# Modulation blocks 5 to 7, the position adds and the order of some stores in a diffusion backbone on eight cores

### What is the reference?

```python
def modulate(x, g, shift, scale):
    return rms_norm(x, g) * (1 + scale) + shift
...
def swiglu(x, w_gate, w_up, w_down):
    return (jax.nn.silu(x @ w_gate) * (x @ w_up)) @ w_down
...
def rg_lru(x, h0, w_r, b_r, w_i, b_i, lam, reverse):
    ...
    r = jax.nn.sigmoid(jnp.einsum('bthi,hij->bthj', xh, w_r).reshape(B, T, D_RNN) + b_r)
    i = jax.nn.sigmoid(jnp.einsum('bthi,hij->bthj', xh, w_i).reshape(B, T, D_RNN) + b_i)
    ...
    a_cum, b_cum = lax.associative_scan(_lru_combine, (a, bx), reverse=reverse, axis=1)
...
def mixer(h, h0_f, h0_b, p):
    z = h @ p['w_in']  # (B, T, IN_COLS)
    xr, gr, u, v, ga, gb = jnp.split(z, IN_SPLITS, axis=-1)
    xr = centred_dwconv(xr, p['conv_w'], p['conv_b'])
    hf = rg_lru(xr, h0_f, ..., False)
    hb = rg_lru(xr, h0_b, ..., True)
    y_rnn = jax.nn.gelu(gr) * (hf + hb)
    y_g = chunk_gmlp(jax.nn.gelu(u), jax.nn.gelu(v), p['gmlp_norm'], p['w_s'], p['b_s'])
    merged = jax.nn.sigmoid(ga) * (y_rnn @ p['w_br']) + jax.nn.sigmoid(gb) * (y_g @ p['w_bg'])
    return merged @ p['w_out'], hf[:, -1], hb[:, 0]
...
def trunk_layer(x, cond, h0_f, h0_b, p):
    m = (jax.nn.silu(cond) @ p['w_mod'] + p['b_mod']).reshape(cond.shape[0], N_MOD, 1, D_MODEL)
    sh1, sc1, g1 = m[:, 0], m[:, 1], m[:, 2]
    sh2, sc2, g2 = m[:, 3], m[:, 4], m[:, 5]
    sh3, sc3, g3 = m[:, 6], m[:, 7], m[:, 8]
    x = x + 0.5 * g1 * swiglu(modulate(x, p['norm1'], sh1, sc1), ...)
    y, hf, hb = mixer(modulate(x, p['norm2'], sh2, sc2), h0_f, h0_b, p)
    x = x + g2 * y
    x = x + 0.5 * g3 * swiglu(modulate(x, p['norm3'], sh3, sc3), ...)
    return x, hf, hb
...
    xc = x_prompt                      # context first, scans start at zero
...
    xs = x_sample + grid_pos_embed(x_sample.shape[1], x_sample.dtype)[None]
```

### What was edited?

Blocks 5, 6 and 7 are computed as six halves, each with one weight piece and its own PSUM bank, at steps 8, 12, 18, 22, 26 and 30 of the context mixers; their casts and those of the pieces f2 and wo are issued by GpSimd there, by one table. The casts of the pieces wv, wu and f1 stand at other steps of the loop. The position adds go from GpSimd to VectorE, one per step where there were two. In the loop the squares of the next tile follow two steps later, its norm one step later, and the product y of a context unit comes one step after its backward scan. The forward scans of latent tiles 0 and 1 are stored by ScalarE's queue in place of GpSimd's, and the TH tile that such a scan read is free once the scan is over. In SyncE's list the store of the tile sxm and that of shm stand ahead of the wu loads and the larger moves. In the stage of tile 3 the norm of context tile 9 comes two steps after that of tile 8. In tile 7's backward stage the store of the tile stands at step 5 and the load that follows it at step 11.

The diff, with line numbers of the old and new program:

```diff
@@ -238,6 +238,9 @@
+        def hfq(t):
+            return aq if t < 2 else pq
+
         def stage(t, d):
@@ -315,13 +318,13 @@
                ("gu1", 7), ("gu1", 8), ("gu1", 9), ("mod", 8), ("mod", 9), ("gu1", 10)] + [("wd1", m) for m in range(8)]
-        t_ahead = (16, 26, 34, 36, 54, 56, 65, 67)
-        t_zu = (8, 13, 18, 23, 28, 32, 38, 43, 48, 52, 57, 63, 68, 73, 78, 82)
-        t_zmod = (19, 55, 86)
+        t_ahead = (14, 18, 34, 37, 44, 47, 62, 65)
+        t_zu = (8, 13, 18, 23, 28, 32, 38, 43, 48, 52, 57, 63, 68, 73, 77, 81)
+        t_modm = (8, 12, 18, 22, 26, 30)
         t_mcv = (7, 9, 10, 15, 17, 18, 19, 21, 22, 23, 24, 25, 27, 28, 29, 30)
         t_mga = (10, 12, 14, 17, 20, 21, 22, 24, 25, 26, 27, 28, 30, 31, 32, 33)
-        t_mex = (14, 19, 22, 24, 26, 28, 31, 33)
-        t_msc = (17, 18, 20, 21, 23, 24, 25, 26, 27, 28, 29, 30, 32, 33, 35, 36)
+        t_mex = (16, 19, 22, 24, 26, 28, 31, 33)
+        t_msc = (18, 19, 20, 21, 23, 24, 25, 26, 27, 28, 29, 30, 32, 33, 35, 36)
         t_fcv = (7, 9, 12, 14, 17, 19, 22, 23)
@@ -334,9 +337,9 @@
         ZU = {(8 + i % 2, i // 2): b for i, b in enumerate(t_zu)}
-        ZCV, ZGA, ZIX, ZEX, ZSF, ZSB = ({b + k: u for u, b in ZU.items()} for k in (0, 3, 4, 5, 6, 7))
+        ZCV, ZGA, ZIX, ZEX, ZSF, ZSB, ZY = ({b + k: u for u, b in ZU.items()} for k in (0, 3, 4, 5, 6, 7, 8))
         AHEAD = dict(zip(t_ahead, (("wv", 0), ("wv", 1), ("wu", 0), ("wu", 1), ("f1", 0), ("f1", 1), ("f1", 2), ("f1", 3))))
-        ZMOD = {s: 5 + i for i, s in enumerate(t_zmod)}
+        MODM = {s: (5 + i // 2, i % 2) for i, s in enumerate(t_modm)}
         MU = [(t, c) for t in (0, 1) for c in range(8)]
@@ -346,6 +349,8 @@
         BHF = [{s: c for c, s in enumerate(x)} for x in (t_bhf, t_bhf0)]
+        M_CAST = {0: ("mod", 10), 8: ("mod", 11), 9: ("mod", 12), 16: ("mod", 13), 22: ("mod", 14), 23: ("f2", 0), 25: ("f2", 1),
+                  26: ("mod", 15), 27: ("f2", 2), 29: ("f2", 3), 30: ("wo", 0), 31: ("wo", 1)}
         P1H = [((kind, i, "c"), q) for kind, i in P1P for q in (0, 1)]
@@ -393,6 +398,15 @@
                 ins.then_inc(*pe.did("mod", i))
+
+            def modh(i, h):
+                b = fill(("mh", i, h), "ve", "mh", i, h, 1)
+                x = piece(("mod", 2 * i + h, "c"), "pq", ("pe", "mh", i, h))
+                for m in range(4):
+                    for kc in range(8):
+                        ins = e.matmul(b[:, m * 2:m * 2 + 2], lhsT=x[:, kc * 512 + m * 128:kc * 512 + (m + 1) * 128],
+                                       rhs=SB2[:, kc, :], start=kc == 0, stop=kc == 7)
+                ins.then_inc(*pe.did("mh", i, h))
@@ -634,15 +648,13 @@
                     ns(2, t - 1)
-                if s == 23:
+                if s == 24:
                     ns(1, t + 1)
...
                         gr(9, c, ps, XM)
-                if z in ZMOD:
-                    mod(ZMOD[z], "pq")
                 if z in ZCV:
@@ -674,6 +686,8 @@
                     mix(9, g - 2)
+                if s in MODM:
+                    modh(*MODM[s])
                 if g in (0, 4):
@@ -696,11 +712,9 @@
                     if s == 2:
-                        if t == 3:
-                            ns(3, 8)
-                            ns(3, 9)
-                        else:
-                            ns(2, t - 1)
+                        ns(*((3, 8) if t == 3 else (2, t - 1)))
+                    if s == 4 and t == 3:
+                        ns(3, 9)
                     if s == 24 and t < 7:
@@ -885,8 +899,10 @@
                     if was:
-                        if stage(t, d) in "MF":
-                            q.wait_ge(*pq.by("hf", was[0], was[1]))
+                        if stage(t, d) in "MF" and nm == "TI":
+                            q.wait_ge(*hfq(was[0]).by("hf", was[0], was[1]))
+                        elif stage(t, d) in "MF":
+                            q.wait_ge(*ve.by("sc", was[0], was[1], 0))
                         else:
@@ -1010,7 +1026,7 @@
                             for m in (2 * j - 20, 2 * j - 19):
-                                sq(1, 0, m, X2, ("po", "pos", 0, 0, m))
+                                sq(1, 0, m, X2, ("ve", "pos", 0, 0, m))
                         if 18 <= j < 22:
@@ -1028,8 +1044,8 @@
                     rs(2, 9)
-                if 12 <= s < 20:
-                    sq(1, t + 1, s - 12, xf(t + 1), ("po", "pos", t + 1, 0, s - 12))
+                if 14 <= s < 22:
+                    sq(1, t + 1, s - 14, xf(t + 1), ("ve", "pos", t + 1, 0, s - 14))
                 if 25 <= s < 29:
@@ -1064,6 +1080,12 @@
             def mconv(s):
+                if s - 1 in MSC:
+                    t, c = MSC[s - 1]
+                    a, n, s0 = win(t)
+                    q.wait_ge(*ve.by("sc", t, c, 0))
+                    q.wait_ge(*aq.turn())
+                    e.dma_start(out=HFS[c][:, a:a + n], in_=jb("TI", t, c, 0)[0][:, s0:s0 + n]).then_inc(*aq.did("hf", t, c))
                 if s - 1 in MCV:
@@ -1117,11 +1139,9 @@
                     if s == 2:
-                        if t == 3:
-                            rs(3, 8)
-                            rs(3, 9)
-                        else:
-                            rs(2, p)
+                        rs(*((3, 8) if t == 3 else (2, p)))
+                    if s == 4 and t == 3:
+                        rs(3, 9)
                     if 3 <= s < (7 if t == 3 else 5):
@@ -1130,7 +1150,7 @@
                     if 12 <= s < 20 and t < 7:
-                        sq(1, t + 1, s - 12, XG[(t + 1) % 2], ("po", "pos", t + 1, 0, s - 12))
+                        sq(1, t + 1, s - 12, XG[(t + 1) % 2], ("ve", "pos", t + 1, 0, s - 12))
                     if s == 25 and t < 7:
@@ -1324,6 +1344,20 @@
+            def modh(i, h):
+                b = bank("mh", i, h)
+                k, r = i // 3, 8 * i + 4 * h
+                for c in range(2):
+                    tt(MOD[:, c, r:r + 4], b[:, 0:8].rearrange("p (r c) -> p r c", c=2)[:, :, c], VT[:, R_BMOD + r:R_BMOD + r + 4], ALU.add, "mh", i, h, c)
+                if h == 0:
+                    return
+                for c in range(2):
+                    q.wait_ge(*ve.by("mh", i, h, c))
+                    if i % 3 == 1:
+                        stt(NS[:, c, k, :], MOD[:, c, 8 * i:8 * i + 8], 1.0, VT[:, R_N1 + 8 * k:R_N1 + 8 * k + 8], ALU.add, ALU.mult, "ms", i, c)
+                    elif i % 3 == 2:
+                        ts(GH[:, c, k, :], MOD[:, c, 8 * i:8 * i + 8], 0.5, None, ALU.mult, None, "ms", i, c)
+
             def h(w, t, j, *free):
@@ -1379,6 +1413,16 @@
                 stt(x[:, m, :], x[:, m, :], vt(R_NF + m), RS[rsr.at(("f", t))][:], ALU.mult, ALU.mult, "fy", t, m)
+
+            def pos(t, again, m, x, *key):
+                q.wait_ge(*sp.by(*key))
+                q.wait_ge(*ac.by("sin"))
+                v = x[:, m, :].rearrange("p (a b) -> p a b", b=64)
+                if m < 4:
+                    tab = TAB[:, m, 8 * t:8 * t + 8].unsqueeze(2).broadcast_to([128, 8, 64])
+                else:
+                    tab = TAB[:, m - 4, :].unsqueeze(1).broadcast_to([128, 8, 64])
+                tt(v, v, tab, ALU.add, "pos", t, again, m)
@@ -1647,6 +1691,9 @@
                         h(1, t, 2 * i)
+                    if i in (4, 5):
+                        for m in range(4 * i - 16, 4 * i - 12):
+                            pos(0, 0, m, X2, "x", 0)
                     if 9 <= i < 11:
@@ -1675,13 +1722,13 @@
                         ap(2, u, m, xf(u))
-                if s == 22:
+                if 14 <= s < 22:
+                    pos(t + 1, 0, s - 14, xf(t + 1), "x", t + 1)
+                if s == 23:
                     ab(1, t + 1)
...
                         ap(1, t + 1, m, xf(t + 1))
-                if z in ZMOD:
-                    mod(ZMOD[z])
                 if z in ZCV:
@@ -1700,7 +1747,8 @@
                     sc(*ZSB[z], 1)
-                    y(*ZSB[z])
+                if z in ZY:
+                    y(*ZY[z])
@@ -1722,6 +1770,8 @@
                     rv(8 + s % 2, s // 2)
+                if s - 1 in MODM:
+                    modh(*MODM[s - 1])
                 if s in MCV:
@@ -1744,7 +1794,7 @@
                 for s in range(30):
-                    if s == 0:
+                    if s == (3 if t == 3 else 0):
                         ab(*((3, 9) if t == 3 else (2, p)))
@@ -1753,6 +1803,10 @@
                                 ap(2, p, m, xf(p))
+                    if 12 <= s < 20 and t < 7:
+                        pos(t + 1, 0, s - 12, XG[(t + 1) % 2], "x", t + 1)
+                    if 15 <= s < 23 and t == 3:
+                        pos(3, 1, s - 15, XG[1], "xr", 3)
                     if s == 23 and t < 7:
@@ -1765,7 +1819,7 @@
                     else:
-                        down(1, t, s - NJ, xf(t), *([("po", "pos", 3, 1, s - NJ)] if t == 3 else []))
+                        down(1, t, s - NJ, xf(t), *([("ve", "pos", 3, 1, s - NJ)] if t == 3 else []))
```

(53 more changed lines are left out.)

### What does the profiler show before the change?

How to read it: one execution, slowest core, us unless ns; L and a number is a source line. 1 busy time by engine, 2 the same in 40 slices (tenths; PEclk the granted TensorE clock), 3 DMA queues, 4 the chain that set the end, 5 groups by cost and what they waited for, 6 DMA issues and landing times.

```text
span 3865.6 us, 54869 instructions; the slowest of 8 cores (3830.5 to 3865.6 us)
## 1 busy us (share of the span) xinstructions
PE 3721.8 (96%) x17769; PEld 1698.2 (44%) x17769; DVE 2049.6 (53%) x3127; ACT 1877.4 (49%) x2897; POOL 627.0 (16%) x649
## 2 busy tenths in 40 slices
PE   5999998999999999999999999999999999999999
PEld 2444433444444444444444444444444444444445
DVE  4542775676575766663644454544445444544532
ACT  5124665566556666654642534436264453634431
POOL 1211242311222222110020011110111101011010
PEclk9999998999999999999999999999999999999999
DMA  9978778656688666668565645555554555546543
GB/s 310 297 220 237 177 180 193 167 196 158 206 255 254 216 207 228 223 178 222 128 204 197 228 159 210 179 191 191 192 200 164 190 190 188 212 158 221 175 155 131
DMA packets 129926, 772.06 MB, mean 200 GB/s; under 512 B 15632, under 2 KB 18864, under 8 KB 68656
## 3 DMA queue, kind: packets, MB, share of 16 engines
q1 hardware_dynamic: 89696, 629.84, 48.6%
q0 software_dynamic: 22672, 107.25, 12.5%
q10 hardware_dynamic: 17280, 31.46, 2.7%
HBM read 683.27 MB, written 141.58 MB: 213 GB/s over the span
## 4 chain that ended last, share of the span: by engine, by line
PE 85%; DMA 5%; DVE 4%; issue 2%; ACT 2%; POOL 1%; DVEq 0%; ACTq 0%; SPq 0%; POOLq 0%
PE PS L421 34%; PE PS L375 29%; PE PS L459 18%; PE PS L559 3%; PE PS L468 1%; DMA STQ<-w_gu 1%; DMA EWX<-s_wx 1%; DMA WR<-s_gu 1%; DMA WR<-s_wd 1%; ACT L815 1%; DMA XG<-xin 0%; DMA XG<-XA 0%; PE PS L531 0%; DVE ZBB L1304 0%; DMA HFS<-FTI 0%
## 5 line engine op out<-in xcount | busy, mean ns | idle before, releaser
L421 PE MATMUL PS<-XM,WR 128*128 128x512 bf16 x5248 | 1181.8, 384 | 14.8 <-ACT XM L815 3.7
L421 PEld LDWEIGHTS PS<-XM,WR 128*128 128x128 bf16 x5248 | 517.3, 99 | 651.0 <-issue 68.1
L459 PE MATMUL PS<-H,WR 128*128 128x512 bf16 x3344 | 746.2, 385 | 15.8 <-DMA WR<-s_wd 13.5
L815 ACT ACTIVATE TMP<-PS 128x512 f32<-128x512 f32 x640 | 377.9, 597 | 778.8 <-PE PS L421 409.1
L1295 DVE TENSOR_TENSOR H<-TMP,PS 128x512 bf16<-128x512 f32 x440 | 298.8, 685 | 696.3 <-PE PS L421 376.7
L375 PE MATMUL PS<-HM,WR 128*128 128x512 bf16 x2304 | 533.7, 380 | 3.7 <-DVE MXC L1304 3.2
L1939 POOL TENSOR_TENSOR RS<-RS,SQT 128x512 f32<-128x512 f32 x228 | 320.5, 1406 | 1235.3 <-ACT SQT L815 1175.0
L459 PEld LDWEIGHTS PS<-H,WR 128*128 128x128 bf16 x3344 | 330.7, 99 | 423.7 <-issue 61.8
L815 ACT ACT_TABLE_LOAD x228 | 292.5, 1283 | 112.0 <-PE PS L375 41.2
L1304 DVE SCALAR_TENSOR_TENSOR XG<-PS,GH,XG 128x512 f32<-128x512 f32 (+1 forms) x232 | 168.5, 731 | 333.2 <-PE PS L459 234.2
L375 PEld LDWEIGHTS PS<-HM,WR 128*128 128x128 bf16 x2304 | 224.0, 98 | 266.7 <-issue 13.3
(11 more groups left out here) (214 smaller groups left out, 3780.2 us busy)
## 6 DMA issues: line engine op xcount, KB each, us to landing
WR<-s_gu SPq DMA_DIRECT2D x176, 1024.0 KB, 6.4
WR<-s_wd SPq DMA_DIRECT2D x128, 704.0 KB, 4.8
WR<-s_f SPq DMA_DIRECT2D x68, 1024.0 KB, 5.0
STQ<-w_gu SPq DMA_DIRECT2D x22, 1024.0 KB, 13.9
XG<-XA SPq DMA_DIRECT2D x10, 2048.0 KB, 10.1
XG<-xin SPq DMA_DIRECT2D x9, 2048.0 KB, 14.3
WR<-s_wv SPq DMA_DIRECT2D x18, 1024.0 KB, 5.5
WR<-s_wu SPq DMA_DIRECT2D x18, 1024.0 KB, 5.5
```

Of the source, the lines that this page charges most:

```text
L421: ins = e.matmul(b, lhsT=v[:, a, kc, jj * 128:(jj + 1) * 128], rhs=xm[:, kc, :], start=kc == 0, stop=kc == 7)
L459: ins = e.matmul(b, lhsT=p[:, j * 128:(j + 1) * 128], rhs=h[:, j, :], start=j == 0, stop=j == NJ - 1)
L815: e.activation(out=out, in_=in_, func=func, **kw).then_inc(*ac.did(*key))
```

### What were the times without the change?

| | |
|---|---|
| time, median of 3 runs | 3846.13 us |
| the profiled execution's own time | 3867.11 us |
| its span | 3865.6 us |
| TensorE busy | 3721.8 us, 96% |
| VectorE busy | 2049.6 us, 53% |
| ScalarE busy | 1877.4 us, 49% |
| GpSimd busy | 627.0 us, 16% |
| mean granted clock of TensorE, eight cores | 0.977 to 0.988 |
| TensorE in the chain that ended last | 85% |

### What happened to the run time?

Slower: a run takes 1.8% more time than it did.

The changed kernel took 3914.23 us (median, 3909.93 to 3919.75) where the kernel before took 3845.05 us: ratio 1.0182, interval 1.0157 to 1.0206, so 69 us slower. Comparisons here leave out executions in which one die ran at a disturbed clock, so the time given for an experiment is the median of its undisturbed runs.

The account below looks back on a forecast made before the run. TensorE was taken as busy for 96% of the span, so only its idle time and clock between 100 and 1200 us could pay; 11 + 3 + 4 + 3 - 4 + 2 = 19 us saved gave 3827 us, range 3798 to 3854.

Parts of the forecast that it names:

- Later tiles have slack.: Tiles after the loop: position adds moved to VectorE were given no cost of their own there.
- The adds in the loop, 4 us of 16: Latent loop: 24 adds on VectorE, 0.68 us each, 16 us in all, of which about 4 us shows as loss.
- The slower way given beside the forecast, 3862 us: All 16 us of adds delay conv and hidden tiles on VectorE while late transfers merely move, giving 3862 us.
- Down-projection pieces, 11 us and 3 us of clock: Loop, behind block 6: with it gone, 11 us of TensorE's 13.5 us wait saved, and about 3 us of clock.
- The wait for a bf16 conv tile, 4 us, by freeing GpSimd: Near 700 us: GpSimd, freed of position adds behind an input transfer, fetches gate weights; 4 us of 7.1 saved.
- The mixers, 3 us gained, as moving the blocks costs no matmuls: Context mixers: modulation halves put TensorE work ahead of convolutions that came 7.1 us late; 3 us saved.
- Stores, 2 us: ScalarE stores and the order of small stores: about 2 us saved.

### Why was the prediction wrong?

The kernel was forecast 19 us faster, at 3827 us, and came out 69 us slower, at 3914 us. The main cause is the move of the position adds to VectorE, at steps in which ScalarE's list has the square of the same result at its head. With all these adds back on GpSimd and the rest of the change kept, the kernel took 3831.3 us (0.9966 of the time before). With the adds kept on VectorE and the squares one or two steps later, it took 3841.6 and 3845.4 us. So it is the handshake, and not the adds' work or their engine, but for some 6 us: ScalarE waited 147.3 us for adds that stood behind a scan or a product on VectorE, and copied finished conv tiles out of PSUM late.

- **"Later tiles have slack."** This is the step that failed. It was read from TensorE, which had no wait from 1200 to 1700 us, and from engines busy for some 60%. The adds cost 48.8 us there: 818.0 us for tiles 3 to 7 with them on VectorE, 769.2 without. Slack of that kind is an average; ScalarE's squares stood still for adds 27 times in these tiles, 82.2 us in all, and TensorE's wait for the conv tiles behind it grew from 3.4 to 37.3 us.
- **The adds in the loop, 4 us of 16.** They were priced as work, at 0.68 us each, and the price per add was right (684 ns). Together with the eight of tile 0 they cost 29.4 us (mixers' start at 782.8 us with them, 753.4 without), more than all their work. The slower way given beside the forecast, 3862 us, priced them as work too.
- **Down-projection pieces, 11 us and 3 us of clock.** The wait of 13.5 us behind modulation block 6 did go. But the loop gained more than was counted: without the adds on VectorE the mixers began at 753.4 us, where the old loop reached them at 783.1 us (790.3 in a profiled execution with a lower clock). Of these 30 us, 18 were counted, with the conv tile's. About 19 us are idle time of TensorE, about 6 are the matmuls of the blocks, which moved to the mixers, and the rest is clock.
- **The wait for a bf16 conv tile, 4 us, by freeing GpSimd.** With the adds on VectorE this wait grew in total, from 15.5 to 18.7 us. It shrank with the adds left on GpSimd: 8.2 us in all, the longest 2.5 us against 7.1 before. So GpSimd standing behind the input transfer was not needed for it. The mechanism itself exists: with the adds on GpSimd TensorE waited 10.5 us for gate weights that GpSimd fetched behind a transfer and its adds, and 1.0 us with the adds on VectorE.
- **The mixers, 3 us gained, as moving the blocks costs no matmuls.** They lost 18 us instead, 218.6 to 236.9 us core by core, with all adds on GpSimd. The moved blocks cost no matmuls in the sum, but they bring 5.7 us of TensorE's work from the loop into the mixers; most of the rest is idle time. With the scan stores back on GpSimd too the stretch was 237.2 us, so the stores are not the reason. That the halves or the pieces moved with them make the idle time is what is left, and only argued.
- **Stores, 2 us.** No effect of ScalarE's scan stores was shown (3831.3 us with them, 3830.1 without). The order of the small stores was not tried by itself.

Without the adds on VectorE the rest of the change gave 13 us. The terms of the sum that had nothing to do with them came to 11 + 3 + 3 + 2 = 19 us. That these are near each other is luck: the loop gained 30 us where these terms had 14, and the mixers lost 18 us where 3 were to be gained.

### What carries over to other kernels?

Before moving an operation to a faster engine, look at who consumes it and what stands behind the consumer in its list. An operation that ran ahead on an idle engine gave slack to its consumer; on a busy engine the consumer meets it at the end of that engine's previous step, and everything behind the consumer is late. If the move is wanted, put the consumer a step or two after the producer: here this gave back the 69 us without moving a single add.

A large wait is not yet a cost: ScalarE also waited 26.5 us for scans in the mixers, to issue their stores, and taking that wait away brought nothing.

Work that moves from one stage to another is counted in both. The mixers' 18 us look worse, and the loop's 30 us better, by the same 6 us of matmuls.

### What did the runs show of the hardware?

A VectorE operation with two inputs in SBUF stood still for 10 us while GpSimd worked without a gap. The product of two f32 tiles in SBUF runs 96 times in the scans, in the kernel before and in the kernel before with only the adds of tiles 3 to 7 moved to VectorE (groups of instructions: busy us, mean ns, idle before):

```profile
L1304 DVE SCALAR_TENSOR_TENSOR FTI<-FTI,FXC 128x512 f32<-128x512 f32 x96 | 81.1, 844 | 8.9 <-ACT FTI L815 8.9
```

```profile
L1304 DVE SCALAR_TENSOR_TENSOR FTI<-FTI,FXC 128x512 f32<-128x512 f32 x96 | 65.8, 685 | 10.2 <-ACT FTI L815 10.2
```

The means, 844 and 685 ns, suggest that each product is slower beside GpSimd. It is not so: the median is 684 to 686 ns on every core of every kernel here, and a few long ones make the difference. The longest stands in this timeline of the kernel before, in which GpSimd does eight operations without a gap until 1130.36:

```profile
1120.71 10.20 DVE L1304 SCALAR_TENSOR_TENSOR FTI<-FTI,FXC 128x512 f32<-128x512 f32 x1
...
1120.99 1.27 POOL L1939 TENSOR_TENSOR RS<-RS,SQT 128x512 f32<-128x512 f32 x1
...
1129.11 1.25 POOL L1959 TENSOR_TENSOR XG<-XG,TAB 128x512 f32<-128x512 f32 x1
1130.84 0.67 DVE L1295 TENSOR_TENSOR H<-TMP,PS 128x512 bf16<-128x512 f32 x1
```

Each core of the kernel before has such a product, of 7.8 to 10.2 us; with the adds of tiles 3 to 7 moved the longest is 694 ns. The Trainium skill, "SBUF — State Buffer", section "Who interferes with whom", says that a VectorE instruction with two SBUF inputs contends with a GpSimd instruction that reads SBUF, as its second input comes through the shared read interface. These rows agree.

VectorE was no busier after the change, 2036.5 us against 2049.6, with 72 adds more in its list (72 times 0.684 is 49 us). These products explain 15 of the us that went; the others were not followed. So what was priced as the cost of the move did not show in VectorE's busy time, and the kernel was still slower.
